# Expert down weights: from SyncE's transfer queue to ScalarE's, issued two passes ahead throughout

### What does this kernel compute?

```python
for gi in range(N_GROUPS):                                   # 4 groups of 8 experts
    gate = jnp.einsum('td,edf->tef', t, p['w_exp_gate'][gi])   # 1024 x 512 for each expert
    up   = jnp.einsum('td,edf->tef', t, p['w_exp_up'][gi])     # 1024 x 512
    act  = jax.nn.silu(gate) * up * combine[:, gi, :, None]
    y    = y + jnp.einsum('tef,efd->td', act, p['w_exp_down'][gi])   # 512 x 1024
```

### What was edited?

The downs of passes 4 to 14 are issued by ScalarE, on its own transfer queue, at the end of the pass that used the same buffer two passes earlier. SyncE keeps gates and ups of all passes, the downs of passes 0 to 3, and the downs of pass 15. The switch from one order to the other in the middle is gone. `load_last` gets a wait on `y_mm`.

```diff
+            def load_rest(first):
+
+                with sp.Fori(3, NPAIR - 1) as p:
+                    load_gate_up(p * 2, first + p)
+                load_last(first + (NPAIR - 1))
...
-            def load_in_turn(e, used, side):
-
-                load_gate_up(e, used)
-                sp.wait_ge(y_mm, 2 * (used - 1))
-                load_down(e, side)
-
-            def load_rest(first):
-
-                load_pair(2 * SWITCH - 4, first + (SWITCH - 2), 1)
-                load_gate_up(2 * SWITCH - 2, first + (SWITCH - 1))
-                with sp.Fori(SWITCH // 2, NPAIR // 2 - 1) as p:
-                    for j in range(2):
-                        load_in_turn(p * 4 + 2 * j, first + (p * 2 + j), j)
-                load_in_turn(NE - 4, first + (NPAIR - 2), 0)
-                load_last(first + (NPAIR - 1))
...
                 load_up(NE - 2, used)
+                sp.wait_ge(y_mm, 2 * (used - 1))
                 for f in range(2 * fh):
...
             load_pair_halves(2, 1, 0)
             load_pair_halves(4, 2, 1)
-            load_pair(6, 3, 0)
-            with sp.Fori(2, SWITCH // 2 - 1) as p:
-                for j in range(2):
-                    load_pair(p * 4 + 2 * j, p * 2 + j, 1 - j)
             load_rest(0)
...
+                    def down_of(e, n, j):
+
+                        act.wait_ge(y_mm, n * 2 + 2)
+                        for i in range(2):
+                            act.dma_start(e_down[j][i][:], a["w_down"][bass.ds(e + i, 1)].rearrange("o p (k n) -> p o k n", o=1, n=D)[:, 0])\
+                                .then_inc(ed_loaded[j], 16)
...
                     with act.Fori(0, rounds) as r:
-                        with act.Fori(0, NPAIR // 2 - 1) as p:
+                        for j in range(2):
+                            experts(r * NPAIR + j, j)
+                        with act.Fori(1, NPAIR // 2 - 2) as p:
                             for j in range(2):
                                 experts((r * (NPAIR // 2) + p) * 2 + j, j)
+                                down_of(p * 4 + (2 * j + 4), (r * (NPAIR // 2) + p) * 2 + j, j)
+                        experts(r * NPAIR + (NPAIR - 4), 0)
+                        down_of(NE - 4, r * NPAIR + (NPAIR - 4), 0)
+                        experts(r * NPAIR + (NPAIR - 3), 1)
                         experts(r * NPAIR + (NPAIR - 2), 0)
                         experts(r * NPAIR + (NPAIR - 1), 1, last_of=r)
```

More of the change, by code:

```diff
@@ L928, in _ @@
                     load_down(0, 0)
-                    with sp.Fori(0, SWITCH // 2 - 1) as p:
-                        for j in range(2):
-                            load_pair(p * 4 + 2 * j, r * NPAIR + (p * 2 + j), 1 - j)
+                    for q in range(3):
+                        load_pair(2 * q, r * NPAIR + q, 1 - q % 2)
                     load_rest(r * NPAIR)
```

### What does the profiler show before the change?

One profiled execution on the slowest core, in us unless ns is written; L12 is line 12 of the kernel. 1 busy time (PEld: TensorE's weight loads), 2 busy tenths in 40 slices (PEclk: granted clock), 3 DMA queues, 4 the chain that ended last, 5 costly groups with the idle time before them and its releaser, 6 DMA issues.

```text
span 1303.8 us, 23723 instructions
## 1 busy us (share of the span) xinstructions
PE 1257.8 (96%) x10226; PEld 979.2 (75%) x10226; DVE 493.4 (38%) x840; ACT 429.0 (33%) x739; POOL 208.9 (16%) x270
## 2 busy tenths in 40 slices
PE   9999999999999999989999899999999999999997
PEld 7999997888999999889999798544444554444443
DVE  5634262533346556543344776311111111111113
ACT  5353325433244457364446553000100010101004
POOL 1056000000222211700111054001000000100003
PEclk9999999999999999999999999999999999999999
DMA  7244249441362133442213459999999999999996
GB/s 267 98 144 156 99 153 366 162 166 61 98 216 85 65 106 106 140 123 73 58 41 114 149 193 363 410 404 430 429 431 430 408 427 431 430 431 431 429 424 245
DMA packets 71251, 319.11 MB, mean 245 GB/s; under 512 B 30399, under 2 KB 38975, under 8 KB 46593
## 3 DMA queue, kind: packets, MB, share of 16 engines
q1 hardware_dynamic: 68864, 313.98, 61.6%
q0 software_dynamic: 2304, 3.94, 0.8%
HBM read 297.05 MB, written 25.30 MB: 247 GB/s over the span
## 4 chain that ended last, share of the span: by engine, by line
PE 39%; DMA 10%; DVE 4%; ACT 3%; issue 1%; SPq 0%; POOL 0%; DVEq 0%; ACTq 0%
PE pp L1231 20%; DMA e_up<-in_w_up 9%; PE pp L1048 6%; PE pp L1220 5%; PE pp L1098 2%; PE pp L1159 1%; PE pp L1143 1%; PE pp L1103 1%; PE pp L1158 0%; ACT yt L2011 0%; DMA s_ring<-in_state_gdn 0%; DVE inv_s L598 0%; DVE inv L605 0%; ACT f_sq L2008 0%; DVE s_ring L2649 0%
## 5 line engine op out<-in xcount | busy, mean ns | idle before, releaser
L1048 PE MATMUL pp<-ht_h,w_h 128*128 128x260 f32 x1152 | 242.0, 291 | 2.3 <-DVE w_l L2248 1.8
L1048 PE MATMUL pp<-ht_h,w_l 128*128 128x260 f32 x1152 | 232.0, 283 | 0.0
L1048 PE MATMUL pp<-ht_l,w_h 128*128 128x260 f32 x1152 | 231.7, 283 | 0.0
L1048 PEld LDWEIGHTS pp<-ht_h,w_h 128*128 128x128 f32 x1152 | 177.9, 189 | 7.0 <-issue 4.3
L1048 PEld LDWEIGHTS pp<-ht_l,w_h 128*128 128x128 f32 x1152 | 177.7, 189 | 0.0
L1048 PEld LDWEIGHTS pp<-ht_h,w_l 128*128 128x128 f32 x1152 | 177.6, 189 | 0.0
L2248 DVE TENSOR_TENSOR w_l<-raw,w_h 128x2048 fp32r<-128x2048 f32 x51 | 118.5, 2323 | 106.5 <-ACT w_h L1650 106.4
L1231 PE MATMUL pp<-e_up,xt 128*64 128x512 f32 x512 | 112.9, 593 | 7.8 <-DMA e_up<-in_w_up 7.8
L1231 PE MATMUL pp<-e_gate,xt 128*64 128x512 f32 x512 | 112.6, 592 | 1.1 <-DVE xt L2777 1.1
L1220 PE MATMUL pp<-sel,h2p 104*128 104x128 bf16 x1920 | 112.2, 219 | 1.5 <-DVE sel L2721 1.5
L1231 PE MATMUL pp<-e_down,act_t 128*64 128x512 f32 x512 | 113.4, 595 | 0.0
(11 more groups left out here) (464 smaller groups left out, 1808.0 us busy)
## 6 DMA issues: line engine op xcount, KB each, us to landing
e_gate<-in_w_gate SPq DMA_DIRECT2D x13, 4096.0 KB, 17.9
raw<-in_w_blk SPq DMA_DIRECT2D x51, 1024.0 KB, 5.4
e_up<-in_w_up SPq DMA_DIRECT2D x12, 4096.0 KB, 20.8
e_down<-in_w_down SPq DMA_DIRECT2D x22, 2048.0 KB, 22.5
e_down<-in_w_down SPq DMA_DIRECT2D x16, 1024.0 KB, 9.5
e_up<-in_w_up SPq DMA_DIRECT2D x7, 2048.0 KB, 15.3
e_gate<-in_w_gate SPq DMA_DIRECT2D x6, 2048.0 KB, 12.0
kv_ring<-in_cache_k SPq DMA_DIRECT2D x8, 1024.0 KB, 6.8
```

Of the source, the lines that this page charges most:

```text
L1048: last = mm(dst, w_[:, k, cs], x_[:, k, ts], start=(k == 0 and q == 0), stop=(k == KD - 1 and q == 2))
```

### How long did it take before?

| | |
|---|---|
| median of 3 runs | 1309.07 us (1308.36 to 1312.19) |
| profiled execution | 1305.67 us |
| its span | 1303.8 us |
| mean granted TensorE clock | 0.996 |
| TensorE busy | 1257.8 us, 96% of the span |
| read from HBM | 297.05 MB |
| expert passes in the trace | from 823.6 us to 1279.4 us |

### What did the forecast say?

It took the expert stage as bound by bytes moved. Order and competition made 9.5 us, so 1315.2 us for the profiled execution (1305.67); put on the median, 1309.07, that gave 1318.6 us, range 1311 to 1325.

### What happened to the run time?

The edit cost 1.0% of the run time.

The changed kernel takes 1323.34 us (median of 4 runs, 1320.21 to 1325.13) where the kernel before took 1309.8 beside it: a ratio of 1.010 with a 95% interval of 1.0081 to 1.0119. In a later set of runs it was 1319.29 against 1310.54, 1.0069 (1.0042 to 1.0096). The forecast was 9.5 us slower; the two comparisons say 13.5 and 8.8.

What follows compares the result with a forecast made beforehand.

Steps and rivals of the forecast that it cites:

- The order: From pass 8 one more pair of downs passes before the ups; ups of pass 14 land 8.4 us later.
- The pass's length: In the expert stage, every pass after the ups of pass 7 land costs 29.89 us, at 430 GB/s.
- The competition: Downs on ScalarE's queue compete with arriving ups for 5.76 us; half, 2.88 us of downs, goes ahead of the ups.
- equal share: Two weight queues each get half of the transfer engines; 1316 to 1321 us, chance 0.50.
- turns of one: Transfer engines alternate between queues one for one, not by whole packets; loss 9.5 us instead of 11.5.
- The end: Pass 15 is fetched as now; nothing more is lost or won after pass 14.
- Costs put at nothing: ScalarE's issues (0.9 us, in idle time) and the wait in `load_last` cost 0; later output rows are hidden.
- expected signs: Signs if right, among them: downs on ScalarE's queue land 17 to 20 us after issue, output rows at about 15 us.
- case 4: Rival: downs go first, loss 12.4 us, 1321.5 us, or alternation costs rate, up to 1325; chance 0.20.

Runs made afterwards that it cites:

- one-queue kernel: The kernel before with downs two passes ahead to the end, all on SyncE's queue, no switch: ratio 1.0058, later 1.0073 to the kernel before.
- experiment 2: The changed kernel with ScalarE issuing downs of passes 4 to 7 only, SyncE in turn from pass 8: ratio 1.0007 to the kernel before, stage 452.4 us.
- kept-busy: The changed kernel with twelve small matmuls that feed nothing before the wait for ups, passes 4 to 13: ratio 1.0063, later 1.0069 to the kernel before.
- last set: Changed, one-queue and kept-busy kernels in one set of runs on one chip: ratios 1.0069, 1.0073 and 1.0069 to the kernel before.
- experiments 5 and 7: 5: changed kernel with twelve added small matmuls before waits for ups, passes 4 to 13, ratio 1.0063 to the kernel before. 7: changed kernel unchanged, 1318.12 us.

### Why was the prediction right, and where it was off?

**The order, predicted 8.4 us: measured 8.4.** The one-queue kernel's stages are 457.6 and 457.7 us, those of before 448.7 and 449.6, 7.9 to 9.0 us apart and 8.4 on average; by the ratios its times are 7.6 and 9.6 us longer. That is the main term, and experiment 2 shows the other side: with the order of before from pass 8 on, and the second queue up to there, the loss is gone from the times.

**The pass's length, 29.89 us: right.** Ups of passes 7 and 13 start at 1042.31 and 1221.77, 179.46 us for six passes, 29.91 each. No gain in rate: 430 GB/s.

**The competition, predicted 1.1 us on top (9.5 - 8.4): 0 to 2.7.** The changed kernel's stages are 460.3, 457.7 and 460.1 us, on average 1.7 over the one-queue kernel. The equal share that I took is there (80 packets against 80). The row that I took it from couldn't show it: 144 mostly small packets against 163 say nothing of the length of a turn, so the prediction's "turns of one" said more than its row. The records of single transfers in the first profile do show it. In order of start they chain, each beginning where another ends, into 16 engines. Where a row of q10 (16 KB) follows one of q1 on the same engine and q1 has more to come, the next row is q1's again in over 98 of 100 cases, of some 1,100 between 900 and 1290 us; where several records begin together the chain is a choice. By the Trainium skill's "DMA: Bandwidth & Descriptors", "Queues, rings and completion order", with a whole packet from one queue before the next, the loss would have been 11.5 us by the prediction's estimate. For these 16 KB rows the records don't agree with that: turns are of one row. The stage alone wouldn't have decided it: the first profile has 11.6 us, the second 8.5 (457.7 against 449.2).

The size fits too. Ups have landed when the last of the 16 engines has its rows: in pass 4 the median engine is done at about 948 us, the last at 951.48, and the matmuls start at 951.96. On that engine, 3 to 6 rows of downs stand among its 16 rows of ups in the passes of the first two profiles that wait; at 0.61 us each they are 1.8 to 3.7 us, where the prediction had 2.88. In the passes that don't wait it is 0 to 2 rows.

The shape varies. In the first profile every third pass waits 2 to 4 us, with under 1 us in between; in the second, eight of the ten passes from 4 to 13 wait, 0.8 to 2.2 us each, as the prediction drew. In both the steps with waits are 14.3 us longer together, where 18 were predicted; slow matmuls add 6.1 and 3.5. As I read it, a late pass issues its downs late, and these then miss the next pass's ups, which the 0 to 2 rows agree with; no run tested that by itself.

**What the sum didn't have: slow matmuls and a hole.** After some waits the up matmuls run slow at first, 6.1 us in the first profile. These aren't lost one for one, since the next pass then has little or no wait; but in pass 4 they came on top of a wait of 3.6 us, the pass ended that much later, its downs were issued at 976.25, and the transfers ran dry from 976 to 980: (430 - 242) x 4 / 430 = 1.7 us that no later pass gives back. Over the profiles the hole goes with the longer stage: from 882 to 1240 us those with stages of 459.8 to 460.3 (the changed kernel twice, and the kept-busy one of the last set) move 428 GB/s, those with 457.7 to 458.1 (experiments 5 and 7) 430; 2 / 430 of 358 us are 1.7 us. In each of the three slower ones a hole follows slow up matmuls by 24 or 25 us: 242 GB/s from 976 to 980, 315 from 1212 to 1216 in the set of three (slow in pass 12), 356 from 944 to 948 in the kept-busy kernel (slow in pass 3). But six other passes with slow matmuls, two in each profile of the changed kernel, left no hole worth over 0.6 us. That slow matmuls open the hole is therefore likely and not shown.

**The end: right.** Pass 14 doesn't wait, and from 1242 to 1272 us the transfers have slack (360 GB/s).

**Costs put at nothing: right.** The issues on ScalarE, the wait in `load_last`, the later output rows: no gate or down matmul of a later pass waits in any profile of the changed kernel. Two expected signs were off: downs on ScalarE's queue land 14.1 to 15.1 us after issue (medians), not 17 to 20, since q1 has little left for part of that time (34 packets against 129 of q10 from 946 to 952 us); and output rows take some 12 us, up to 14, not 15.

**The rest of the 13.5 us.** The stages account for 8.5 to 11.6 us. The first comparison has some 2 to 5 us beyond that, which no experiment brought back: in the later set the same program lost 8.8 us. This stays open. The first median, 1323.34 us, lies above the 1316 to 1321 that the prediction gave for equal shares, in the part of its range that came from case 4; but the downs don't go first here, and the rate isn't lower. That this number fell inside the range is luck; the 1319.29 of the later set is near the 1318.6 of its sum.

### What carries over to other kernels?

When transfers are the bound, ask of a new order which bytes must pass before the ones that the next matmul waits for. The second queue moved no more bytes here (430 GB/s with one and with two), and fetching earlier what is needed late was paid by what is needed soon. Letting the queues run empty was worse still (401 GB/s, 24 us): hold a transfer back only while others are queued.

### What did the runs show of the hardware that I had not expected?

TensorE's granted clock fell after waits. In pass 4 of the changed kernel, after 3.57 us without a matmul, it was 0.50 for the first 5 us of the up matmuls (1.2 GHz instead of 2.4), and then 1.00:

```profile
952.00:954.00 2.00, 2.00 (x6) 0.73 (x8) 0.00 (x0) 0.00 (x0) 0.00 (x0) 0.50 1.06 451
954.00:956.00 2.00, 2.00 (x6) 0.47 (x4) 0.00 (x0) 0.00 (x0) 0.00 (x0) 0.50 1.03 442
...
958.00:962.00 4.00, 4.00 (x28) 1.39 (x25) 0.20 (x1) 0.00 (x0) 0.03 (x1) 1.00 1.01 434
```

It doesn't follow each wait: after 3.13 us in pass 13 the up matmuls took 7.09 us, and in the second profile of the kernel before one of 1.93 us was enough for 8.78. What it added to the up matmuls of a pass was 1.6 to 2.8 us. A stage that is bound by transfers can take that back: the second profile of the changed kernel has 3.5 us of it and the stage of the one-queue kernel, 457.7 us.
